# Hybrid decoder layer on eight cores: low parts of the delta-net's weights on VectorE in 512-column pieces, two output-projection units unsplit, TensorE's stream portioned place by place

## What was changed

What it does:

- The low parts of the delta net's K and V units (heads 1 to 7) and of the output projection move from GpSimd to VectorE: `split_piece` subtracts 512 columns at a time, four pieces per unit. `lower(n)` does the next n pieces of one running list. Placement: 4 pieces before turn 0; in each of turns 0 to 6 eight pieces: 2 at the turn's start, 1 after `inv_t` of level 0, 1 after `prod` of levels 1, 3, 4 and 5, 1 after `inv_t` of level 3; in turn 7 the remaining 48, mostly two or three at each step of a level. GpSimd keeps its small operations and the low parts of the stages before.
- `s_lo` now counts four per unit (in `split_lo`, too), so that a unit is ready after its fourth piece.
- Units `OUT0 + 1` and `OUT0 + 2` are plain: 8 of the 60 blocks are one f32 matmul in place of two fp32r ones, and need no high and low parts. 13 split units of the output projection remain. `MIX` lists the 112 matmuls.
- ScalarE makes the high parts of the third and fourth of those at the end of turn 6, the others in turn 7.
- `FILLS[h]` has 28 numbers, one per place. For turns 0 to 5 they equal the old ones. Turn 6 has 106 items (104 before), turn 7 103 (113 before).

```diff
-IS_SPLIT += [True] * (UNITS_OUT - 1) + [False] * (1 + UNITS_Q)
+PLAIN_MIX = (1, 2)
+IS_SPLIT += [i not in PLAIN_MIX for i in range(UNITS_OUT - 1)] + [False] * (1 + UNITS_Q)
...
+MIX = [(b, term) for b in range(EARLY_BLOCKS) for term in (range(2) if IS_SPLIT[OUT0 + b // KQ] else (None,))]
+PIECES = 4
+PIECE = UNIT // PIECES
-FILLS = [(6, 5, 5, 4, 3, 4, 2)] * (GH - 2) + [(5, 5, 5, 3, 1, 0, 1), (6, 5, 4, 3, 2, 2, 2)]
-SHARED_MEM, SHARED_OUT, SHARE = range(2, UNITS_MEM), range(OUT0 + 2, Q0 - 1), 1408
-SHARED = [*SHARED_MEM, *SHARED_OUT]
+FILLS = [[6] + [5] * 16 + [5] * 2 + [4] + [3, 4, 3, 4, 3, 4, 3] + [2, 2]] * (GH - 2)
+FILLS += [[6] + [5] * 16 + [5] * 2 + [2] + [1] * 7 + [1, 0], [3] + [2] * 2 + [4, 5] * 7 + [4] * 2 + [4] + [3] * 7 + [0]]
+SHARED, SHARE = range(2, UNITS_MEM), 1408
...
+    def split_piece(self, eng, c, i):
+        hi, lo = self.parts(c)
+        cols = slice(i * PIECE, (i + 1) * PIECE)
+        if i == 0:
+            eng.wait_ge(self.s_hi, ORDER[c] + 1)
         eng.tensor_tensor(lo[:, cols], self.slot(c)[:, cols], hi[:, cols].bitcast(F32), ALU.subtract).then_inc(self.s_lo, 1)
...
-        eng.wait_ge(self.s_lo, ORDER[c] + 1)
+        eng.wait_ge(self.s_lo, PIECES * (ORDER[c] + 1))
...
                 if place == 0 and term == 0:
                     core.wait_split(pe, c)
+                elif place == 0 and term is None:
+                    core.wait_loaded(pe, c)
...
+                w = (core.slot(c) if term is None else core.parts(c)[term])[:, place * COLS:(place + 1) * COLS]
+                mm = pe.matmul(bank[:, d % 2, :], o.bitcast(F32) if term is None else o, w, start=first, stop=last)
...
+            split_units = [unit(h, u) for h in range(1, GH) for u in (K, V)] + MIX_SPLIT
+            def lower(n):
+                for i in range(lowered[0], lowered[0] + n):
+                    core.split_piece(dve, split_units[i // PIECES], i % PIECES)
+                lowered[0] += n
             def turn(h):
...
+                lower(2 if more else 3)
...
-                        if not more:
-                            split_rest(0)
-                            split_rest(1)
+                        lower(1 if more else 3)
...
                         if not more:
-                            split_rest(2 * lv + 1)
+                            lower(2 if lv < TOP else 3)
+                        elif lv in (1, 3, 4, 5):
+                            lower(1)
...
                     if not more:
-                        split_rest(2 * lv + 2)
+                        lower(2 if 0 < lv < TOP else 3)
+                    elif lv == 3:
+                        lower(1)
...
+                    if not more and 0 < lv < TOP:
+                        lower(2)
...
             # GpSimd's turn
-                    core.split_lo(pool, later(h, K))
-                    if h + 2 == GH:
-                        core.split_lo(pool, later(h, V))
                     inv_norms(h + 1)
-                    if h + 2 < GH:
-                        core.split_lo(pool, later(h, V))
                     masked_decay(h + 1)
-                else:
-                    for c in range(OUT0 + 2, Q0 - 1):
-                        core.split_lo(pool, c)
```

More of the change, by code:

```diff
@@ L996, in later @@
         def later(h, u):
-            return unit(h + 2, u) if h + 2 < GH else OUT0 + (K, V).index(u)
+            return unit(h + 2, u) if h + 2 < GH else MIX_SPLIT[(K, V).index(u)]
+        MIX_SPLIT = [c for c in range(OUT0, Q0 - 1) if IS_SPLIT[c]]
+        EARLY_HI = 4
         def chunk(tile, n):
@@ L1095, in mix @@
             def mix(n):
-                b, term = divmod(n, 2)
+                b, term = MIX[n]
                 d, i = divmod(b, len(EARLY_HEADS))
                 c, place = OUT0 + b // KQ, b % KQ
-                first, last = i == 0 and term == 0, i == len(EARLY_HEADS) - 1 and term == 1
+                first, last = i == 0 and not term, i == len(EARLY_HEADS) - 1 and term != 0
                 if first:
@@ L1108, in mix @@
                     core.wait_split(pe, c)
[L1109 removed]
+                elif place == 0 and term is None:
+                    core.wait_loaded(pe, c)
+                if EARLY_HEADS[i] == GH - 2 and d == 0:
                     pe.wait_ge(s_ot, GH - 1)
[L1112 to L1116, removed]
+                o = core.o_parts[:, EARLY_HEADS[i], :, :].rearrange("p a n -> p (a n)")
+                w = (core.slot(c) if term is None else core.parts(c)[term])[:, place * COLS:(place + 1) * COLS]
+                mm = pe.matmul(bank[:, d % 2, :], o.bitcast(F32) if term is None else o, w, start=first, stop=last)
+                if place == KQ - 1 and term != 0:
+                    mm.then_inc(core.s_plain_used if term is None else core.s_split_used, 1)
                 elif last:
@@ L1143, in turn @@
                 more = h + 1 < GH
-                first, level, top, inverse, values, states, end = FILLS[h]
+                places = iter(FILLS[h])
                 for x in (Q, K, V):
@@ L1156, in turn @@
                 pe.matmul(QK_PS, chunk(y_k, LAST), y_q[:, :], start=True, stop=True).then_inc(s_qk, 1)
-                fill(first)
+                fill(next(places))
                 for lv in range(LEVELS):
-                    some = level if lv < TOP else top
                     if lv:
-                        fill(some)
+                        fill(next(places))
                         pe.wait_ge(s_x, (LEVELS - 1) * h + lv)
@@ L1179, in turn @@
                     if lv < TOP:
-                        fill(level)
+                        fill(next(places))
                         pe.wait_ge(s_xt, LEVELS * h + lv + 1)
@@ L1219, in turn @@
                         square_sums(h + 1)
-                fill(end)
+                fill(next(places))
                 if more:
                     broadcast_betas(h + 1)
-                    fill(end)
+                    fill(next(places))
+                assert not [*places], h
             project(0, K, (0, SPLIT_MM // 4))
@@ L1479, in turn @@
                         apply_gate(h - 1)
-                    if not more and lv in (2, 4):
-                        add_partial(lv // 2 - 1)
+                    if not more and 0 < lv < TOP:
+                        lower(2)
+                    if not more and lv in (1, 4):
+                        add_partial(lv // 4)
                     if lv == 1:
```

26 lines of the change are left out of this document (14 added, 12 removed).

## The program it belongs to

```python
# mixing_block: 8 delta-net heads, 4 stick-breaking heads, 4 memory heads, head size 128
proj = h @ w_in                                   # [512, 2048] @ [2048, ...]
q, k, v = heads(silu(causal_conv(gdn_qkv, conv_w)))
# per head, chunked: lower = strict(k_beta @ k.T) * decay; a_mat = lower + I
u = triangular_solve(a_mat, v_beta); w = triangular_solve(a_mat, k_beta * exp(g))
# scan over chunks: v_new = u - w @ S; o = q*exp(g) @ S + qk @ v_new; S = S*exp(g_last) + k_end.T @ v_new
o_gdn = rms_norm(o, gdn_norm_w) * silu(z)
return concatenate([o_gdn, o_sb, o_mem]) @ w_out  # [512, 2048] @ [2048, 2048]
# then layer_norm(ALPHA*h + mix), peer_ffn (top-16 experts per head, rows gathered from u and v), layer_norm
```

## The kernel as it stood

| | |
|---|---|
| time, median of 3 executions | 1310.58 us (1307.99 to 1313.55) |
| span of the profiled execution, slowest core (core 5) | 1303.0 us |
| spans of the eight cores | 1289.7 to 1303.0 us |
| delta net, from the barrier before it to the last turn's end | 281 to 835 us |
| busy: PE, DVE, ACT, POOL | 816.6, 831.3, 219.2, 477.1 us |

### Its profile

The page is one execution under the profiler, slowest core; times in us unless marked ns, Lnnn a source line. Parts: engine busy times, 40 slices in busy tenths (PEclk is TensorE's granted clock), DMA queues, the critical chain, the costliest instruction groups (busy, mean ns, idle before and its releaser), DMA issues. The chain is left out here.

```text
span 1303.0 us, 11751 instructions; the slowest of 8 cores (1289.7 to 1303.0 us)
## 1 busy us (share of the span) xinstructions
PE 816.6 (63%) x4534; PEld 677.0 (52%) x4534; DVE 831.3 (64%) x1297; ACT 219.2 (17%) x387; POOL 477.1 (37%) x267
## 2 busy tenths in 40 slices
PE   3769999997989898989898868775311302000001
PEld 2769888866777787878786646454211202000000
DVE  6981011125466656565657587438989888899777
ACT  1443221213011101021111134010100100101000
POOL 3664223233111212121213167114476474285621
PEclk9787999987999889999999868877656656555556
DMA  7628334414203121313223237399999999999994
GB/s 226 215 80 275 105 122 130 129 19 138 106 33 106 41 97 41 101 41 125 45 94 105 94 111 236 125 333 342 339 334 345 336 335 322 335 344 332 344 343 163
DMA packets 38810, 243.87 MB, mean 187 GB/s; under 512 B 4801, under 2 KB 9185, under 8 KB 9441
## 3 DMA queue, kind: packets, MB, share of 16 engines
q0 software_dynamic: 18432, 134.23, 30.2%
q1 hardware_dynamic: 16626, 107.05, 25.3%
q10 hardware_dynamic: 3696, 1.84, 1.0%
HBM read 242.03 MB, written 1.06 MB: 187 GB/s over the span
## 5 line engine op out<-in xcount | busy, mean ns | idle before, releaser
L270 POOL TENSOR_TENSOR w_lo<-w_raw,w_hi 128x2048 fp32r<-128x2048 f32 (+1 forms) x33 | 149.0, 4516 | 199.2 <-ACT w_hi L263 199.1
L1943 DVE SCALAR_TENSOR_TENSOR u_rows<-u_rows,h 128x2048 f32<-128x2048 f32 x64 | 146.5, 2292 | 45.6 <-DMA u_rows<-in_peer_u,expert 45.3
L293 PE MATMUL bank<-act_hi,w_hi 128*128 128x512 f32 x384 | 171.9, 448 | 2.1 <-PEq L154 2.1
L293 PE MATMUL bank<-act_hi,w_lo 128*128 128x512 f32 x384 | 163.9, 427 | 0.0
L293 PE MATMUL bank<-act_lo,w_hi 128*128 128x512 f32 x384 | 163.4, 425 | 0.0
L1999 POOL DMA_INDIRECT v_rows<-in_peer_v,expert x64 | 100.4, 1568 | 160.7 <-DVE acc L1959 148.6
L1959 DVE SCALAR_TENSOR_TENSOR acc<-v_rows,weights,acc 128x2048 f32<-128x2048 f32 (+1 forms) x67 | 150.7, 2253 | 2.9 <-issue 0.9
L302 PEld LDWEIGHTS bank<-act_own,w_raw 128*128 128x128 f32 x768 | 129.3, 210 | 16.2 <-issue 1.7
L1999 POOL DMA_INDIRECT u_rows<-in_peer_u,expert x64 | 115.7, 1808 | 44.5 <-issue 16.7
L302 PE MATMUL bank<-act_own,w_raw 128*128 128x64 f32 (+1 forms) x768 | 122.8, 279 | 1.3 <-PEq L154 1.3
L1832 PE MATMUL bank<-ident,q 128*128 128x128 f32 x16 | 4.8, 397 | 187.1 <-ACT q L1851 187.1
(11 more groups left out here) (328 smaller groups left out, 1751.8 us busy)
## 6 DMA issues: line engine op xcount, KB each, us to landing
w_raw<-in_w_gdn SPq DMA_DIRECT2D x32, 1024.0 KB, 9.1
w_raw<-in_w_att SPq DMA_DIRECT2D x16, 1024.0 KB, 11.1
w_raw<-in_w_out SPq DMA_DIRECT2D x16, 1024.0 KB, 5.9
w_raw<-in_peer_wq SPq DMA_DIRECT2D x11, 1024.0 KB, 13.9
w_raw<-in_w_mem_kv SPq DMA_DIRECT2D x8, 1024.0 KB, 11.0
late_raw<-in_peer_wq SPq DMA_DIRECT2D x5, 1024.0 KB, 12.7
w_raw<-in_mem SPq DMA_DIRECT2D x2, 1024.0 KB, 10.0
h<-in_x SPq DMA_DIRECT2D x2, 1024.0 KB
```

The costliest lines, as they stand in the source:

```text
L270: eng.tensor_tensor(lo[:, cols], self.slot(c)[:, cols], hi[:, cols].bitcast(F32), ALU.subtract).then_inc(self.s_lo, 1)
L293: mm = pe.matmul(out, w, x, start=(m == 0), stop=(m == SPLIT_MM - 1))
L1943: dve.scalar_tensor_tensor(out=x, in0=x, scalar=1.0, in1=h1[:, :], op0=ALU.mult, op1=ALU.mult, accum_out=dots[:, e:e + 1]).then_inc(s_dot, 1)
```

## Measured

Run time went down by 7.0%.

The kernel after takes 1219.28 us (median of 4, 1218.55 to 1254.62) against 1309.28 us (1307.44 to 1313.55) for the kernel before on the same chip: ratio 0.9298, interval 0.9251 to 0.9345. Disturbed executions count in the medians given here and not in the ratios. The change makes the kernel about 90 us faster; 79.8 us were forecast, and 1231 us.

A forecast was written before the change was run, and what follows sets the result against it. TensorE sets turns 0 to 5, delayed because VectorE waits out GpSimd's low parts. Gains 46.3 + 6.5 + 9 + 18 = 79.8 us; 1303.0 - 79.8 = 1223, plus 7.6 gives 1231 us, range 1219 to 1244.

The forecast's parts named there:

- Turns 0 to 5: Delta net's first six turns: TensorE's waits and slow clock go, pieces are added; 359.1 to 312.8 us, 46.3 gained.
- The bare turn: One of turns 0 to 5 without waits and clock loss, if pieces cost nothing: 51.1 us.
- the pieces: Eight VectorE pieces in each of turns 0 to 5, mostly covered by idle time: 1.0 us a turn, bounds 0 and 5.5.
- The wait forecast at L1184 or L1140: Expected sign at each turn's start: a TensorE wait of about 1 us.
- Turn 6: Seventh turn: waits of 2.8 and 3.9 us and 3.3 of clock go, less 1.0 for pieces; 9 us gained.
- Turn 7: Last turn: VectorE becomes the bound, 53.7 us busy plus about 5 of waits; 59 us, 18 gained.
- Prologue: Before turn 0: TensorE's 6.0 us wait at L1055 goes, plus 0.5 for clock; 6.5 us gained.
- No piece hidden: Rival for the turns: every piece moves the chain by 0.69 us, 31 us more, 1262 us; chance 0.13.
- Turn 7 starves: Rival: late slots or high parts stall VectorE's list, costing up to 18 us, 1249 us; chance 0.15.
- The port pair the other way: Rival: pieces wait out GpSimd's small operations, at worst 2.6 us a turn, 1237 to 1249 us; chance 0.12.
- Pieces long themselves: Rival: pieces in the turns are long without GpSimd; at 2 us each, 1366 us; chance 0.04.
- The lower bound of the sum: Fastest whole time by the bounds together, 52 + 8 + 11 + 22 us gained: 1213 us.

The follow-up runs named there:

- e3: Kernel after plus, on GpSimd at the old low-part places in turns 0 to 5, a 2048-column multiplication by ones that nobody waits for; 1276.65 us, ratio 0.9714.
- e2: Kernel after with the low parts of K and V of heads 1 to 7 back on GpSimd at their old places; 1279.46 us, ratio 0.9719.
- e1: Kernel before with only the K and V low parts (heads 1 to 7) as pieces on VectorE, output projection as before; 1263.28 us, ratio 0.9615.
- e7: Kernel after without the 56 K and V pieces, TensorE multiplying by the high part instead, so output not the layer's; 1210.55 us, ratio 0.9230.
- e12: Kernel after, reordered ahead of turn 0, two pieces moved from before low_t to behind inv_t, even portions in the last turn; 1223.86 us, ratio 0.9318.
- e8: Kernel after with no output-projection unit multiplied unsplit: 8 more pieces and 9 more items in the last turn; 1236.43 us, ratio 0.9415.
- e4: Kernel after plus two GpSimd zero fills of 2048 columns at each old low-part place in turns 0 to 5, h1's load moved later; 1244.31 us, ratio 0.9460.
- e5: Kernel after, but VectorE makes each low part in one 2048-column instruction where the fourth piece stood; 1240.04 us, ratio 0.9400.

## Looking back

### Why the prediction held, point by point

Core 5 of before against core 0 of after, from their timelines: start -3.1, prologue -2.4, turns 0 to 6 -60.9, last turn -23.4, rest +4.1: 85.7 us of span, against 79.8.

**The cause.** VectorE's `tensor_scalar` waits out GpSimd's operation: shown by e3 (the stall without the low part) and e2 (back with it). That the fall of the granted clock comes with these waits, 0.95 before and in e3 and 1.00 after and in e1, is shown too.

**Turns 0 to 5.** Predicted 312.8 us, measured 307.8. The bare turn was sized right, 51.1 us against 50.9 in e7: the waits and the 5% of clock behind them were both gone. (5% of 359.1 us is 18.0, where the sum has 16.8; with 18.0 the bare turn would have been 50.9.) The term that was mis-sized is the pieces, 1.0 us a turn for 0.4. At the turn's start I had 1.4 us of pieces meet 0.7 us of cover; two pieces take 1.2 us from start to start, and the cover is 0.88. No wait for the gated output shows in these turns with one piece there; with three it is 1.3 us (e12). The wait forecast at L1184 or L1140 (now L1207, L1164) did not come: no turn before the last has one.

**Turn 6.** Predicted 52.3, measured 51.7. The size is right; that it belongs to the output projection's half of the change (e1, e2) the prediction does not say.

**Turn 7.** Predicted 59 us, measured 53.8. The mechanism was right, as VectorE stands at the top of its load, but two terms were too high. VectorE's groups of that turn:

```profile
L289 DVE TENSOR_TENSOR act_lo<-w_raw,act_hi 128x512 fp32r<-128x512 f32 x46 | 29.3, 682 | 0.0
L1492 DVE TENSOR_TENSOR v_new<-bank,level_mask 128x512 f32<-128x512 f32 x5 | 3.4, 689 | 0.6 <-PE bank L1190 0.6
```

The 46 pieces in it take 29.3 us, 0.64 each since neighbours overlap, where 48 x 0.69 = 33.1 stood in the sum; the rest of VectorE's work is 47.5 - 29.3 = 18.2 us against 20.6. Idle is 6.3 us against 5. That the two units unsplit cover TensorE's start was said and agrees with e8; what I left out is that without such cover the clock falls.

**Prologue.** This step failed: "TensorE's 6.0 us wait at L1055 goes". It is 8.2 us on the profiled core. VectorE's 8.6 us of stalls went, and `squares_k` starts at 318.5 in place of 325.5, but then `exp_run` came last, behind a high part that waited for its load. The trace before could have told it: behind its first stall VectorE already stood 4.8 us for `exp_run` there, so that only the second stall, behind this wait, was on the path.

```profile
316.70 0.69 DVE L1384 TENSOR_TENSOR decay<-log_run,gate_cols 128x512 f32<-128x512 f32 x1 [4.76 <-ACT exp_run L1287]
```

The gain is 5.3 us by medians and 2.4 on the profiled cores, not 6.5.

**The rivals.** No piece hidden: e7 puts their cost at 0.4 of a possible 4.5 to 5.5 us a turn. Turn 7 starves: no wait of VectorE stands ahead of a piece (idle 0.0 above). The port pair the other way: it is there, on the power of GpSimd only (0.54 us at its shortest, 1.67 as its median of 8), and costs nothing that shows: VectorE takes its result up about 3 us after it ends (from 536.9 to 539.8 in turn 4), when its own list comes to it. Pieces long themselves: at most 0.69 us.

**The rest.** The median lies 2.0 us over the profiled span, not 7.6; with the stages' 5.9 us more that makes, but for rounding, the 11.7 us between 1231 and 1219.3. The lower bound of the sum was added wrong: with 93 us gained it is 1303.0 - 93 + 7.6 = 1218 us, not 1213.

### What to carry over

Where a long instruction on GpSimd stands beside one of VectorE that should be short, compare their end times; if they agree, move the work off GpSimd (another moment of it was not tried here), and count the clock that TensorE loses behind the wait. Work that goes to a chain's engine costs its length less the idle time at its place: 0.4 us for eight pieces of 0.68 in places with cover, 1.0 us more when three of them stand together ahead of something that is picked up at once. Where two engines meet at every step, keep work ready for TensorE at the moment the other has its longest list: with the 8 plain blocks at the last turn's start its clock stayed at 1.00, and without them, with two more pieces at each of the first two places, it fell to 0.58.

### What the runs showed of the hardware

- GpSimd's operations that only write hold up VectorE's `tensor_scalar` as well: beside zero fills one of 0.43 us took 1.52 and one of 0.15 us took 1.59; instructions with two SBUF inputs kept their length beside the fills, three in 0.93 us (e4).
- It goes both ways: a power of GpSimd on 64 x 1 elements took 1.67 us beside two pieces of VectorE, 0.54 without (after, e12).
- One subtraction of 2048 columns on VectorE took 2.28 us against 4.5 to 4.9 on GpSimd (e5, e1).
